# Moving the modulation's columns from GpSimd to VectorE, and to other places in the weight stream

## The diff under test

GpSimd's `modulation` is removed, and VectorE gets one of its own: eight dependent passes over 128x128 pieces into `MP`, which run at the fifth step of a tile. The tiles `ada` move in the order of loading: none behind the convolution's tiles, the output's and the second matrix's; one behind each `yc` tile of the gates, and one behind each of the `up` tiles 1 to 16 of the networks' first part. Each column is made in the `ga` or `gate` tile that follows (the last of the gates in the first `out` tile), and TensorE's matmul on it stands at the third step of the tile after that. The weights in HBM stay in their old order, by `TILE`.

```diff
+TILES = []
 for _l in range(LAYERS):
...
+ADA_FFN = 2 * KT
+def load_order():
+
+    out, l = [], 0
+    for name in TILES:
+        if name[0] == "ada":
+            continue
+        out.append(name)
+        if name[0] == "yc":
+            out.append(("ada", 24 * name[1] + name[2]))
+        elif name[0] == "up" and 1 <= name[2] <= ADA_FFN:
+            out.append(("ada", 24 * name[1] + KT + name[2] - 1))
+    return out
+STREAM = load_order()
 PLACE = {name: i for i, name in enumerate(STREAM)}
...
 # tensor_program: convolution, gates, out_of_mixers, ffn, down
-            state["late"] = lambda pair=pair: modulate(l * 24 + pair)
...
             whole(chunk(("ga", l, j), m.HH, m.HL))
+            if j:
+                state["late"] = lambda j=j: modulate(l * 24 + j - 1)
             whole(chunk(("gb", l, j), m.HH, m.HL))
...
-            state["late"] = lambda o=o: modulate(l * 24 + KT + o)
-        late()
+            if o == 1:
+                state["late"] = lambda: modulate(l * 24 + KT - 1)
         mean_of_out(2 * l)
...
             whole(chunk(("gate", l, j), m.HH, m.HL))
+            if 2 <= j <= ADA_FFN + 1:
+                state["late"] = lambda j=j: modulate(l * 24 + KT + j - 2)
             whole(chunk(("up", l, j), m.HH, m.HL))
...
-            state["late"] = lambda o=o: modulate(l * 24 + 2 * KT + o)
-        late()
         mean_of_out(2 * l + 1)
...
 # vector_program
-    def chunk(name, done=None, nk=KT, split_at=0):
+    def chunk(name, done=None, nk=KT, split_at=0, column=None):
 
         for k in range(nk):
             if k == split_at:
                 split_lo(N[name] + 1)
             if k == LATE_AT:
                 late()
+            if k == COLUMN_AT and column is not None:
+                modulation(column)
...
+    def modulation(idx):
+
+        place = PLACE["ada", idx]
+        w = m.WR[:, place % RAW, :, :]
+        e.wait_ge(*c.at("landed", place))
+        if ADA_BEFORE[idx] is not None:
+            e.wait_ge(*c.at("misc_free", "mod", ADA_BEFORE[idx]))
+        else:
+            e.wait_ge(*c.at("cond"))
+        e.tensor_scalar(m.MP[:, :], w[:, 0, :], m.CS[:, 0:1], None, ALU.mult).then_inc(*c.up("ada", ("ada_part", idx, 0)))
+        for k in range(1, KT):
+            e.wait_ge(*c.at("ada_part", idx, k - 1))
+            e.scalar_tensor_tensor(m.MP[:, :], w[:, k, :], m.CS[:, k:k + 1], m.MP[:, :], ALU.mult, ALU.add).then_inc(
+                *c.up("ada", ("ada_part", idx, k), *([("ada_sum", idx)] if k == KT - 1 else [])))
...
-            whole(chunk(("ga", l, j), lambda: gate_in(l, j, 0, "ga", l, j)))
+            whole(chunk(("ga", l, j), lambda: gate_in(l, j, 0, "ga", l, j), column=l * 24 + j - 1 if j else None))
+            if j:
+                state["late"] = lambda j=j: modulated(l * 24 + j - 1)
...
-            whole(chunk(("gate", l, j), lambda: ffn_gate(l, j)))
+            whole(chunk(("gate", l, j), lambda: ffn_gate(l, j),
+                        column=l * 24 + KT + j - 2 if 2 <= j <= ADA_FFN + 1 else None))
+            if 2 <= j <= ADA_FFN + 1:
+                state["late"] = lambda j=j: modulated(l * 24 + KT + j - 2)
             whole(chunk(("up", l, j), lambda: ffn_up(l, j)))
...
 # pool_program: modulation(idx) and its three calls
-        e.tensor_tensor(w, w, m.CS[:, :].unsqueeze(2).to_broadcast([P, KT, P]), ALU.mult).then_inc(
-            *c.up("ada", ("ada_product", idx)))
...
-            modulation(l * 24 + pair)
...
-            modulation(l * 24 + KT + o)
...
-            modulation(l * 24 + 2 * KT + o)
...
 # sync_program
-        e.dma_start(m.WR[:, r, :, :], m.d["weights"][place]).then_inc(*c.up(f"landed{r}", ("landed", place), by=16))
+        e.dma_start(m.WR[:, r, :, :], m.d["weights"][TILE[name]]).then_inc(*c.up(f"landed{r}", ("landed", place), by=16))
```

More of the change, by code:

```diff
@@ L23 @@
 LATE_AT = 2
+COLUMN_AT = 4
 EPS = 1e-6
@@ L27 @@
 TABLES = {"sigmoid": 2, "ln_exp": 6, "silu": 18}
-STREAM = []
+TILES = []
 for _l in range(LAYERS):
-    STREAM += [("k", _l, t) for t in range(2)] + [("v", _l, t) for t in range(2)] + [("q", _l, j) for j in range(KT)]
+    TILES += [("k", _l, t) for t in range(2)] + [("v", _l, t) for t in range(2)] + [("q", _l, j) for j in range(KT)]
     for _j in range(KT):
-        STREAM += [("cc", _l, _j), ("cx", _l, _j), ("cb", _l, _j), ("ada", _l * 24 + _j)]
+        TILES += [("cc", _l, _j), ("cx", _l, _j), ("cb", _l, _j), ("ada", _l * 24 + _j)]
@@ L36 @@
     for _j in range(KT):
-        STREAM += [("ga", _l, _j), ("gb", _l, _j), ("ya", _l, _j), ("yc", _l, _j)]
+        TILES += [("ga", _l, _j), ("gb", _l, _j), ("ya", _l, _j), ("yc", _l, _j)]
     for _j in range(KT):
-        STREAM += [("out", _l, _j), ("ada", _l * 24 + KT + _j)]
+        TILES += [("out", _l, _j), ("ada", _l * 24 + KT + _j)]
     for _j in range(FT):
-        STREAM += [("gate", _l, _j), ("up", _l, _j)]
+        TILES += [("gate", _l, _j), ("up", _l, _j)]
     for _j in range(KT):
-        STREAM += [("down", _l, _j, k) for k in range(3)] + [("ada", _l * 24 + 2 * KT + _j)]
+        TILES += [("down", _l, _j, k) for k in range(3)] + [("ada", _l * 24 + 2 * KT + _j)]
@@ L44 @@
 for _m in range(3):
[L45 to L48, removed]
+    TILES += [("z", 4 * _m + j) for j in range(4)] + [("v2", 2 * _m + j) for j in range(2)]
+TILES += [("z", 12 + j) for j in range(4)] + [("kvc",), ("v2", 6), ("fg",)]
+TILES += [("phi", j) for j in range(4)]
+TILES += [("mixed", j) for j in range(KT)]
@@ L49 @@
 for _j in range(FT):
-    STREAM += [("gate2", _j), ("val2", _j)]
+    TILES += [("gate2", _j), ("val2", _j)]
 for _j in range(KT):
-    STREAM += [("down2", _j, k) for k in range(3)]
-NCH = len(STREAM) + 1
+    TILES += [("down2", _j, k) for k in range(3)]
+NCH = len(TILES) + 1
+TILE = {name: i for i, name in enumerate(TILES)}
+ADA_FFN = 2 * KT
[10 more added lines that the diff above has]
+    return out
@@ L54 @@
+STREAM = load_order()
 PLACE = {name: i for i, name in enumerate(STREAM)}
+_ADA = [name[1] for name in STREAM if name[0] == "ada"]
+ADA_BEFORE = {idx: _ADA[i - 1] if i else None for i, idx in enumerate(_ADA)}
 GEMM = [name for name in STREAM if name[0] != "ada"]
@@ L1284, in cut_u @@
             *c.up("u_lo", ("u", l, pair)))
-    def after_conv(l, pair):
-        modulated(l * 24 + pair)
-        cut_u(l, pair)
     def convolution(l, i):
@@ L1294, in convolution @@
             yield from chunk(("cb", l, pair), lambda: conv_out(l, pair))
-            state["late"] = lambda pair=pair: after_conv(l, pair)
+            state["late"] = lambda pair=pair: cut_u(l, pair)
     def keep_probabilities(at, w, hd, k):
@@ L1410, in out_of_mixers @@
         for o in range(KT):
-            whole(chunk(("out", l, o), lambda: copy_out(2 * l, o, "out", l, o)))
-            state["late"] = lambda o=o: modulated(l * 24 + KT + o)
-        late()
+            whole(chunk(("out", l, o), lambda: copy_out(2 * l, o, "out", l, o), column=None if o else l * 24 + KT - 1))
+            if o == 1:
+                state["late"] = lambda: modulated(l * 24 + KT - 1)
         add_out(2 * l, lambda k: m.small("g_post_mix", l * KT + k), lambda k: m.small("g_pre_ffn", l * KT + k),
@@ L1448, in down @@
             whole(chunk(("down", l, o, 2), lambda: copy_out(2 * l + 1, o, "down", l, o, 2), nk=FT - 2 * KT))
-            state["late"] = lambda o=o: modulated(l * 24 + 2 * KT + o)
-        late()
         gain = lambda k: m.small("g_post_ffn", l * KT + k)
@@ L1484, in write_h @@
         lo(KT - 1)
-    e.wait_ge(*c.at("misc_free", "mod", 47))
+    e.wait_ge(*c.at("misc_free", "mod", 24 + KT + ADA_FFN - 1))
     e.tensor_tensor(m.MOD[:, :], m.MOD[:, :], m.small("ada_b", 0, 48), ALU.add).then_inc(*c.up("mod", ("mod",)))
@@ L1893, in pool_program @@
         add_square_of_out(4, o)
-_ADA = [name[1] for name in STREAM if name[0] == "ada"]
-ADA_BEFORE = {idx: _ADA[i - 1] if i else None for i, idx in enumerate(_ADA)}
 def sync_program(e, m, c):
```

## What the kernel has to compute

```python
x = first_block(x, ...)            # two layers
c_act = jax.nn.silu(c)             # 1 x 1024
mod = c_act @ ada_w[0] + ada_b[0]  # 1 x 6144: 48 columns of 128
sh_a, sc_a, gt_a, sh_m, sc_m, gt_m = jnp.split(mod, 6, axis=-1)
h = rmsnorm(x, norm_mix_g[0]) * (1.0 + sc_a) + sh_a
```

## Where the time went without the edit

| what | value |
|---|---|
| median of three runs | 2956.02 us |
| the profiled execution: its own time, its span | 2955.74 us, 2953.9 us |
| mean granted TensorE clock | 0.941 of full speed |
| busy: TensorE, its weight loads, VectorE, ScalarE, GpSimd | 91%, 70%, 47%, 31%, 14% |
| chain that ended last, by engine | TensorE 81%, VectorE 10%, GpSimd 4%, ScalarE 3% |
| L741, high split, ScalarE, 393 times | 1055 ns each |
| L1425, product with the up tile, VectorE, 44 times | 687 ns each |
| L1846, L1849, L1851, L1855, a column's four steps on GpSimd, 48 times | 2370, 1285, 748, 859 ns each |

### One profiled run, no edit

One profiled execution on the slowest core, in us unless ns is written; L12 is line 12 of the kernel. 1 busy time (PEld: TensorE's weight loads), 2 busy tenths in 40 slices (PEclk: granted clock), 3 DMA queues, 4 the chain that ended last, 5 costly groups with the idle time before them and its releaser, 6 DMA issues.

```text
span 2953.9 us, 29435 instructions
## 1 busy us (share of the span) xinstructions
PE 2694.1 (91%) x11163; PEld 2082.0 (70%) x11163; DVE 1397.7 (47%) x2442; ACT 916.2 (31%) x1521; POOL 409.9 (14%) x304
## 2 busy tenths in 40 slices
PE   8998899979999898899997999989977777899999
PEld 6666688758888576667875888866764444678887
DVE  4666644344433466664344444344324656455532
ACT  3233322233222223333223223233232434333321
POOL 0012200611124102110033111430000000100000
PEclk9999999989999999999998999999976676999999
DMA  3111233323234221222332232433210000122332
GB/s 136 65 64 58 72 100 98 131 67 97 94 108 142 77 74 59 71 65 86 100 106 94 93 100 93 137 107 113 81 57 1 0 1 0 63 81 93 100 111 89
DMA packets 67210, 242.16 MB, mean 82 GB/s; under 512 B 7510, under 2 KB 7766, under 8 KB 67072
## 3 DMA queue, kind: packets, MB, share of 16 engines
q1 hardware_dynamic: 65088, 234.44, 24.3%
q0 software_dynamic: 832, 3.75, 0.4%
q10 hardware_dynamic: 1152, 2.10, 0.2%
HBM read 238.12 MB, written 2.13 MB: 81 GB/s over the span
## 4 chain that ended last, share of the span: by engine, by line
PE 81%; DVE 10%; POOL 4%; ACT 3%; issue 2%; DMA 0%; POOLq 0%; SPq 0%; DVEq 0%; ACTq 0%
PE bank L355 22%; PE bank L357 22%; PE bank L356 22%; PE bank L455 3%; PE bank L467 2%; PE bank L446 2%; PE bank L671 1%; POOL WR L1846 1%; DVE WL L1166 1%; PE bank L372 1%; PE bank L642 1%; PE bank L628 1%; POOL WR L1849 1%; PE bank L395 1%; DVE TG L1333 1%
## 5 line engine op out<-in xcount | busy, mean ns | idle before, releaser
L355 PE MATMUL bank<-HH,WH 128*128 128x512 f32 x2088 | 915.4, 438 | 64.4 <-DVE HL L1190 33.9
L356 PE MATMUL bank<-HL,WH 128*128 128x512 f32 x2088 | 825.7, 395 | 0.0
L357 PE MATMUL bank<-HH,WL 128*128 128x512 f32 x2088 | 825.6, 395 | 0.0
L1166 DVE TENSOR_TENSOR WL<-WR,WH 128x1024 fp32r<-128x1024 f32 x393 | 490.7, 1249 | 394.4 <-ACT WH L741 394.4
L741 ACT ACTIVATE WH<-WR 128x1024 fp32r<-128x1024 f32 x393 | 414.7, 1055 | 674.4 <-PE bank L357 643.1
L355 PEld LDWEIGHTS bank<-HH,WH 128*128 128x128 f32 x2088 | 399.1, 191 | 179.9 <-issue 56.5
L356 PEld LDWEIGHTS bank<-HL,WH 128*128 128x128 f32 x2088 | 399.8, 191 | 100.7 <-issue 18.4
L357 PEld LDWEIGHTS bank<-HH,WL 128*128 128x128 f32 x2088 | 398.7, 191 | 86.8
L355 PE MATMUL bank<-FH,WH 128*128 128x512 f32 x528 | 206.6, 391 | 0.0
L357 PE MATMUL bank<-FH,WL 128*128 128x512 f32 x528 | 205.7, 390 | 0.0
L356 PE MATMUL bank<-FL,WH 128*128 128x512 f32 x528 | 205.6, 389 | 0.0
(11 more groups left out here) (296 smaller groups left out, 3252.5 us busy)
## 6 DMA issues: line engine op xcount, KB each, us to landing
WR<-in_weights SPq DMA_DIRECT2D x441, 512.0 KB, 3.5
xT<-in_x SPq DMA_DIRECT2D x8, 256.0 KB, 6.7
out_x<-xT ACTq DMA_DIRECT2D x8, 256.0 KB, 2.1
WINN<-bias_vectors POOLq DMA_DIRECT2D x1, 1824.0 KB, 7.4
WIND<-bias_vectors POOLq DMA_DIRECT2D x1, 1024.0 KB, 10.6
AUX<-in_aux SPq DMA_DIRECT2D x1, 768.0 KB, 8.8
AUX<-in_aux POOLq DMA_DIRECT2D x1, 384.5 KB, 3.8
WIND<-bias_vectors POOLq DMA_DIRECT2D x1, 256.0 KB, 11.0
```

The costliest lines, as they stand in the source:

```text
L355: e.matmul(bank, hi, hi_x[:, k0 + k, :], start=first and k == 0, stop=False)
L356: e.matmul(bank, hi, lo_x[:, k0 + k, :], start=False, stop=False)
L357: mm = e.matmul(bank, lo, hi_x[:, k0 + k, :], start=False, stop=last and k == nk - 1)
L1166: e.tensor_tensor(m.WL[:, s, :, :], m.WR[:, r, :, :], m.WH[:, s, :, :].bitcast(F32), ALU.subtract).then_inc(*c.up("split_lo", ("lo", n)))
```

## Forecast, written ahead of the run

The prediction took TensorE to bound the kernel almost everywhere, GpSimd holding it back only in the mixers' output. It summed 2956 - 20 (GpSimd's columns) + 11 (gates) + 92 (ring) = 3039 us, between 2985 and 3068.

## Timing with the edit

The kernel now needs 1.0% more time.

The changed kernel took 2984.52 us, the median of four runs (2982.67 to 2990.32), beside 2956.22 us of the kernel before on the same chip, the median of four executions, 2953.6, 2956.02, 2956.41 and 4612.11 us; the last is a slow outlier that counts in that median but not in the ratio. The ratio is 1.010; its 95% interval is 1.008 to 1.012: the changed kernel is slower by 1.0%. The profiled execution of the changed kernel is the longest of its four, 2990.32 us.

The account below looks back on a forecast made before the run.

Parts of the forecast that it names:

- The closed chain of the ring: Networks' first part: gate load awaits the column's buffer, closing a 14.0 us chain against 10.88 us; about +92 us.
- The way to the other side: Column finished and buffer reloaded before TensorE's two tiles are over, leaving 2947 us; faster by over 0.2% given 0.11.
- A column on VectorE: Eight dependent passes over 128x128 on VectorE, estimated at 3.0 us a column.
- The wait behind the gates: Behind the gates a column ends some 0.8 us after TensorE asks for it, 14 times: +11 us.
- The gain in the mixers' output: Mixers' output: TensorE's 7.6 us idle there goes with GpSimd's columns, giving back about 8 us in each layer.
- The second parts: The networks' second parts, for which the prediction named no term.
- Only in the mixers' output does GpSimd hold it back: TensorE bounds the kernel almost everywhere; GpSimd holds it back only in the mixers' output, 7.6 us idle there.
- the convolution's ends: Removing GpSimd's columns gives back some 4 us at the two ends of the convolution.

## Review

### Why the prediction had the sign and not the size

**The main cause.** The changed kernel is slower because, in the networks' first part, the load of a gate tile waits for the buffer of a column that is made in the middle of the gate tile before it. A chain runs from the column through the load, the splits, silu and the products to the next column, and it takes 13.98 us in the steps taken apart here, 13.7 to 15.8 us in all, where TensorE needs 10.88 us for its two tiles. That costs 50.5 and 46.7 us in the two layers, 97 us together. With only the column's tile moved one tile on in the ring, so that a less urgent load waits for its buffer, the kernel took 2904.35 us instead of 2984.5: 80 us came back with all of VectorE's passes in place, and of the rest 13 us are TensorE's own matmuls on the columns. This cause outweighs about 74 us that the change gives back elsewhere, and the 16 us that it costs in the gates.

**The closed chain of the ring: right, in size as well.** The prediction added up nine durations and 0.4 us of hand-overs to 14.0 us for two tiles, and to +92 us; the trace has 13.98 us and +97 us. That the two agree to 0.02 us is luck: the load took 3.83 us in place of 3.5, and the hand-overs almost nothing in place of 0.4. With only half of each column added up, which was to shorten the chain by 1.53 us, two tiles took 12.3 us and the kernel 2934.6 us; with silu before the awaited split, which was to take out 1.2 us, they took 12.6 us and the kernel 2942.6 us. The way to the other side that the prediction named, the buffer reloaded before TensorE's two tiles are over, did not come: no full step was under 13.65 us.

**A column on VectorE: right.** Estimated at 3.0 us; the trace has 0.28 + 2.68 us.

**The wait behind the gates: too small.** Put at 0.8 us for each column, 11 us in all, it was 1.14 us, 16 us in all. TensorE was idle for 0.65 us of it; the other half microsecond is its own matmul on the column and the start again behind it, which were left out.

**The gain in the mixers' output: too small.** Put at about 8 us a layer from TensorE's idle time in a window; it was 12.3 and 10.9 us. The norm after this part also waited for GpSimd's last column, which ended 0.74 us before the norm's first matmul in the kernel before; GpSimd's queue, about 6.8 us a tile against TensorE's 5.4, sets that end as well.

**The second parts: put at nothing.** They became 3.5 us shorter in each layer. Their columns' matmuls are gone, 0.24 us in each of seven tiles, and the norm's first matmul comes 0.24 us after the last matmul of the product; in the kernel before it came 1.94 us after it, behind the last column.

**"Only in the mixers' output does GpSimd hold it back": this step failed.** The prediction looked for TensorE waiting on GpSimd, and there is one only there and at the convolution's ends, which it priced at 4 us and which gave 1.5 us. It put the rest of the convolution at nothing. In the convolution GpSimd held up VectorE, and VectorE held up TensorE, so the waits carry VectorE's name. While a column ran on GpSimd, three scaling passes of VectorE took 3.95 us instead of 1.01 us, and TensorE's granted clock fell after the pause: its matmuls followed at 0.43 us (1.2 GHz) instead of 0.23 us (2.4 GHz). The clock averaged 0.83 in 20 us of the kernel before, and 1.00 in the same stretch after. The convolution parts became 22 us shorter in each layer, 44 us in all, against the 4 us of the forecast, because the change ended it. Of the 55 us between the forecast and the measured time, 40 lie in this step. With the kernel before left whole and every second column of GpSimd in the convolution only started a few microseconds later, behind VectorE's scaling and staging passes, it took 2914.1 instead of 2955.2 us, and its convolution parts were 43 us shorter. With the column behind the scaling but across the staging, the staging passes took 3.52 us instead of 0.87 and the kernel 2949.0 us.

The sum with the measured terms is -44 (convolution) - 23 (output) - 7 (second parts) + 16 (gates) + 97 (first parts) = +39 us, and the second block, which wasn't touched, is 5 us shorter: +34 us, as in the two profiled executions. That last 5 us goes with TensorE's clock and not with the change: the second block took 965 us in the three profiled executions in which TensorE stood at the lower clock level for 242 to 246 us of it (the kernel before, the column's tile moved in the changed kernel, the delay behind the staging), and 959 or 960 us in the four with 225 to 232 us (the changed kernel and the other three runs). Why one execution has more of it than another stays open.

The page "SBUF — State Buffer" of the Trainium skill states under "Who interferes with whom": a `tensor_scalar` of VectorE in a two-port mode and a GpSimd instruction exclude each other, and the later one waits for the whole of the other. The trace agrees: GpSimd's step ran from 189.19 to 191.09 us, and the scaling pass that began 0.31 us behind it, at 189.50, ended only at 191.24 us, where such a pass takes 0.35 us alone. Whether these passes run in a two-port mode no run here shows. That page, read against the rows of L1333, which stand among VectorE's groups of the kernel before at 800 and 1047 ns beside 414 and 351 ns for the same shapes, would have pointed to the convolution beforehand.

That the clock drops after a pause and comes back under load is also what "TensorE: Matmul & The Clock Gate", Part 1, of the Trainium skill states, with 1.2 and 2.4 GHz as its two levels. The trace agrees with the levels: 0.43 and 0.23 us for the same matmul.

### What to carry to other kernels

When a buffer of a ring is given to work that ends in the middle of a step, look at which load waits for it, and when that load's tile is needed: add up the links from the end of that work back to its next beginning, and compare with the pace of the bounding engine. Moving the tile by one place in the order of loading was worth 80 us here, with no work added.

Before pricing what leaves an engine, compare the mean of one operation and shape between tiles in VectorE's groups: 1047 ns beside 354 ns for the same pass was the sign here that another engine blocks it, though that engine stood in no wait of VectorE. The collision was also removed by a wait of a few microseconds, but only with the whole group of such passes cleared; the wait that was too short moved it to the next one.

### What the runs showed of the hardware

- A VectorE TENSOR_SCALAR over 128x256 float32 takes 0.35 us alone, and three of them took 3.95 us beside GpSimd's float32 TENSOR_TENSOR steps. It is not the scaling alone: with the column delayed behind it, the staging passes over 128x512, 0.48 us each alone, took 3.52 us for two.
- The same GpSimd step over 128x1024 took 1.90 us when it came first, and 2.81 us in the run where VectorE's low split had begun 0.17 us before it.
- A dependent chain of SCALAR_TENSOR_TENSOR over 128x128 float32 ran at 0.358 us for each pass, with 0.03 us between two.
- The loads of 512 KB landed 3.3 us after their issue at the least, 3.5 us at the median before the change and 3.6 us after it. In the networks' first parts after the change, where the awaited load was issued together with two others, the high split began 3.5 to 5.7 us after the column's end.
